# Forgetting attention: 64 moving value columns on stationary probabilities, scaling after the product, outputs transposed a pair of heads at a time

## The chip, the cores and the metric

One NeuronCore of a Trainium2 chip runs the whole program. The metric is the device time of one execution in microseconds (us). A run's span is the part of it that the hardware profiler covers.

## The reference, cut to what matters

The program is a stack of three blocks on 512 tokens of width 1024, in float32. The change touches one mixer of the third block, the forgetting attention (eight heads of 64 columns, four blocks of 128 queries) and the order of the work around it:

```python
logits = einsum('bhqd,bhkd->bhqk', q[:, :, q0:q1], k[:, :, :q1]) * scale      # q1 = q0 + 128
logits = logits + cum[:, :, q0:q1, None] - cum[:, :, None, :q1]
logits = where(kpos[None, :] <= qpos[:, None], logits, NEG_INF)
p = softmax(logits, axis=-1)
outs.append(einsum('bhqk,bhkd->bhqd', p, v[:, :, :q1]))
...
y = concatenate([rms_norm_3(y_a, gnorm_a_g), rms_norm_3(y_b, gnorm_b_g)], axis=-1)
return y @ w_out
```

y_b is the attention's output, y_a that of a gating unit which is computed before. A feed-forward network with its own normalisation follows.

## The kernel before, in words

Every engine has its own hand-written instruction list; they meet at semaphores only. Activations lie feature-major: 128 features on the partitions, 512 tokens along the free axis. Weights come in panels of 2048 columns through two slots (SyncE loads them at L241, ScalarE casts the high part at L1050, GpSimd computes the low part at L284). An exact product of a 128 x 128 weight tile with 512 tokens is three matmuls (L314 to L316).

The attention stage runs over 32 tiles v. Tile v is head w = v // 4 and query block j = v % 4, so it has j + 1 key blocks of 128. Two heads make a pair p. In iteration v TensorE does, in this order (L990 to L1010):

- the scores of tile v + 1, into PSUM bank 2 or 3 (`fox_score`, L963, L964, L966);
- filler: a share of the query and key projection of the next pair (`fox_panel`, tiles 0 to 22; none where (v + 1) % 8 is 7), in tile 6 the sums of squares of y_a (`gate_sums`, L983), and in tiles 24 to 31 one step each of the first two output tiles of the next matmul (`out_step`, L466, which issues L314 to L316);
- the transposes of tile v's probabilities, 128 x 128 each, into bank 4 or 5 (L1007), after a wait for `pn_ready`;
- the value products of tile v - 1 (`fox_values`, L975): FV, 64 columns of a head, is stationary and 128 transposed probabilities move. The result is feature-major, lands on partitions 0 to 63 or 64 to 127 of bank 6 or 7, and one bank collects a pair of heads. Each float32 product is two matmul instructions, 160 for the stage.

VectorE makes the softmax (`fox_softmax`): row maximum (L2510), its negative multiple (L2512), then a wait for ScalarE's exponential, the reciprocal of the row sum (L2514), and the scaling of the whole row of probabilities (L2516), which signals `pn_ready`. ScalarE computes the exponential with its row sum (L1044), and copies the transposed probabilities out of PSUM (L1693), which signals `pt_ready`. Once a pair is done VectorE copies 128 x 512 to YB (`fox_out`, L2520), and ScalarE squares it (L1044).

At the end TensorE adds the squares of y_b (L983; three products, then the values of tile 31, then the fourth), ScalarE takes the root, VectorE the reciprocal (L2524), then y_b is scaled and split (L2546, L1699, L2551), and TensorE goes on with the output matmul (L314).

Banks 0 and 1 are given out in turn: `take()` on TensorE waits until the consumer of the tile two takes earlier has freed its bank (`a_free0`, `a_free1`); ScalarE and VectorE count the same tiles, with `skip()` for those that the other one reads.

Of the kernel before, what the change touches and what calls it, by code (L numbers as in the profile page):

```python
# [12 lines left out]
ALU = mybir.AluOpType  # L13
# [3 lines left out]
P = 128  # L17
# [3 lines left out]
NQ = S // P  # L21
# [71 lines left out]
def build(nc, x_in, p_in, par_in, con_in, hot_in, rows_in, sguw_in, w_in, ada_in, rel_tmp, out, stage):  # L93
    with ExitStack() as ctx:
# [126 lines left out]
        STAT = a(64)  # L221

# [73 lines left out]
        def _(pe):  # L296
# [671 lines left out]
            def fox_values(v):  # L968
                w, j = divmod(v, NQ)
                p, e = divmod(w, 2)  # L970
                pe.wait_ge(sem("pt_ready"), n["att"] + v + 1)
                if p >= 2:
                    pe.wait_ge(sem("fo_read"), p - 1)
                for kb in range(j + 1):
                    m = nc.tensor.matmul(PS[64 * e:64 * e + 64, 6 + p % 2, P * j:P * (j + 1)], FV[:, kb, 64 * w:64 * w + 64],  # L975
                                         PT_[:, v % 2, P * kb:P * (kb + 1)], start=kb == 0, stop=kb == j, skip_group_check=True)
                if j == NQ - 1:
                    m.then_inc(sem("o_ready"), 1)
# [11 lines left out]
            for v in range(FOX_TILES):  # L990
                j = v % NQ
                if v + 1 < FOX_TILES:
                    fox_score(v + 1)
                fox_panel(v)
                if v == 6:
                    gate_sums(0, range(4), take()).then_inc(sem("a_done"), 1)
                if v >= FOX_TILES - 8:
                    e, k = divmod(v - FOX_TILES + 8, 4)
                    if k == 0:
                        if e == 0:  # L1000
                            open_panel(G_OUT4)
                        ob[e] = take()
                    out_step(G_OUT4, (YH, YL), "gy_ready", P * e, ob[e], k)
                pe.wait_ge(sem("pn_ready"), n["att"] + v + 1)
                pe.wait_ge(sem("pt_ready"), n["att"] + v - 1)
                for kb in range(j + 1):
                    m = nc.tensor.transpose(PS[:, 4 + v % 2, P * kb:P * (kb + 1)], PB_[:, v % 2, P * kb:P * (kb + 1)], IDENT)  # L1007
                m.then_inc(sem("ptr_ready"), 1)
                if v:
                    fox_values(v - 1)  # L1010
            pe.wait_ge(sem("fo_read"), 3)
            gate_sums(1, range(3), 6)
            fox_values(FOX_TILES - 1)
            gate_sums(1, (3,), 6).then_inc(sem("gsum_ready"), 1)
# [24 lines left out]
        def _(act):  # L1039
# [626 lines left out]
            def gate_root(q):  # L1666
                if q:
                    act.wait_ge(sem("gsum_ready"), 1)
                    f(LNB[:, 1, :], psb(6), ACT.Sqrt, scale=1.0 / 512, bias=par("eps"))
# [8 lines left out]
            for v in range(FOX_TILES):  # L1678
# [3 lines left out]
                fox_panel(v)  # L1682
                if 2 <= v < 6:
                    act.wait_ge(sem("ya_ready"), 1)
                    gate_square(0, v - 2, YA)
                if v == 6:
                    gate_root(0)
                if v >= 8 and v % 8 == 1:
# [30 lines left out]
        def _(dve):  # L1719
# [787 lines left out]
            def fox_softmax(v):  # L2507
# [5 lines left out]
                dve.wait_ge(sem("pe_exp"), n["att"] + v + 1)  # L2513
                nc.vector.reciprocal(COLS[:, 4 + j:5 + j], COLS[:, j:j + 1])  # L2514
                dve.drain()
                ts(PB_[:, v % 2, 0:P * (j + 1)], PB_[:, v % 2, 0:P * (j + 1)], COLS[:, 4 + j:5 + j], None, ALU.mult).then_inc(sem("pn_ready"), 1)  # L2516

            def fox_out(p):
                dve.wait_ge(sem("o_ready"), MLA_HEADS + 2 * p + 2)
                nc.vector.tensor_copy(YB[:, p, :], psb(6 + p % 2)).then_inc(sem("fo_read"), 1)  # L2520
# [7 lines left out]
            fox_softmax(0)  # L2528
            for v in range(FOX_TILES):
# [4 lines left out]
                if v and v % 8 == 0:  # L2534
                    fox_out(v // 8 - 1)
                if 8 < v < 13:
# [3 lines left out]
                    split(YA[:, k, :], k, "gy_ready")  # L2540
            fox_out(3)
            skip(2 * 4 - 2 + 1)
# [205 lines left out]
```

## Time and profile before

| what | value |
|---|---|
| three runs | 2630.51, 2633.14, 2635.91 us; median 2633.14 us |
| profiled execution | 2636.3 us, its span 2634.2 us, mean granted TensorE clock 0.97 |
| TensorE matmul busy | 2480.3 us, 94% of the span |
| VectorE, ScalarE, GpSimd busy | 1342.9, 1024.2, 1009.3 us |
| attention stage | about 2052.7 to 2176.6 us from the span's start |

Busy time of PE counts a matmul from its start to the modelled end of its pipeline, so neighbouring matmuls overlap in it; the distance from one start to the next is what a matmul costs in a dense row. PEld is TensorE's weight load. A row of the timeline has start, duration, engine, line, operation, output and inputs, shape, how many instructions were merged into it, and in brackets the idle time of the engine before it with what ended it.

### The profile page before, as it was taken

Reading aid. Unit: us, or ns where it says so; the run is one execution under the profiler, and the core shown is the slowest. Engines: PE = TensorE matmul, PEld = TensorE weight load, DVE = VectorE, ACT = ScalarE, POOL = GpSimd, SP = SyncE. Lnnn points to the kernel's source line nnn. Section 1 sums busy time; section 2 is a strip of 40 time slices with the busy share of each in tenths; the row PEclk is TensorE's granted clock in tenths of the full one; section 3 lists DMA queues with packets and bytes.
Section 4 is the critical chain, followed back from the end, with each engine's and each line's share of the span. In section 5 each row is a group of like instructions: output and inputs, shape, how many; then the busy total and the mean of one; then the engine's idle time right before and its main releaser. Section 6 shows DMA issues by size and latency. Waiting matters only on the chain.

```text
span 2634.2 us, 31252 instructions
## 1 busy us (share of the span) xinstructions
PE 2480.3 (94%) x11706; PEld 1988.1 (75%) x11706; DVE 1342.9 (51%) x1877; ACT 1024.2 (39%) x1327; POOL 1009.3 (38%) x758
## 2 busy tenths in 40 slices
PE   6999899899999899998998899999989998999999
PEld 5887677688887678766767678888869656688886
DVE  6456667866667661444447762222373544522224
ACT  5445576422222543665446442222243433322222
POOL 3332244445554443222443244444424104344442
PEclk8999999999999999999989999999989998999999
DMA  3221497222222122111221122222212102122221
GB/s 137 81 76 53 170 359 261 103 97 96 96 96 96 65 88 73 49 35 51 92 96 49 49 80 96 96 96 96 96 64 101 49 17 80 48 96 96 96 96 63
DMA packets 35813, 245.52 MB, mean 93 GB/s; under 512 B 3935, under 2 KB 3935, under 8 KB 7044
## 3 DMA queue, kind: packets, MB, share of 16 engines
q1 hardware_dynamic: 29952, 207.12, 22.1%
q10 hardware_dynamic: 5764, 37.06, 3.8%
q8 instruction: 66, 1.08, 0.2%
q14 instruction: 31, 0.25, 0.0%
HBM read 242.06 MB, written 2.11 MB: 93 GB/s over the span
## 4 chain that ended last, share of the span: by engine, by line
issue 55%; POOL 28%; PE 15%; DVE 1%; DVEq 0%; POOLq 0%; ACT 0%
POOL WL L284 28%; PE PS L314 5%; PE PS L316 5%; PE PS L315 5%; PE PS L1026 0%; PE PS L375 0%; DVE X L2421 0%; DVE ARENA L2416 0%; POOLq L288 0%; DVE ARENA L1764 0%; DVEq L2087 0%; DVEq L2420 0%; PE PS L380 0%; DVE ARENA L1739 0%; DVEq L1763 0%
## 5 line engine op out<-in xcount | busy, mean ns | idle before, releaser
L284 POOL TENSOR_TENSOR WL<-WT,WH 128x512 fp32r<-128x512 f32 x754 | 1009.1, 1370 | 1590.7 <-ACT WH L1050 1070.2
L314 PE MATMUL PS<-HH,WH 128*128 128x512 f32 x1568 | 624.9, 399 | 33.5 <-POOL WL L284 13.3
L315 PE MATMUL PS<-HL,WH 128*128 128x512 f32 x1568 | 616.7, 393 | 0.0
L316 PE MATMUL PS<-HH,WL 128*128 128x512 f32 x1568 | 616.5, 393 | 0.0
L1378 ACT CAST WH<-WT 128x2048 fp32r<-128x2048 f32 x90 | 172.1, 1912 | 605.5 <-PE PS L314 605.5
L314 PEld LDWEIGHTS PS<-HH,WH 128*128 128x128 f32 x1568 | 297.9, 190 | 113.6 <-POOL WL L284 15.0
L314 PE MATMUL PS<-YH,WH 128*128 128x512 f32 x840 | 333.8, 397 | 26.2 <-DVE ARENA L2343 7.0
L316 PEld LDWEIGHTS PS<-HH,WL 128*128 128x128 f32 x1568 | 298.0, 190 | 63.7
L315 PEld LDWEIGHTS PS<-HL,WH 128*128 128x128 f32 x1568 | 298.3, 190 | 59.5 <-issue 0.2
L315 PE MATMUL PS<-YL,WH 128*128 128x512 f32 x840 | 329.5, 392 | 0.0
L316 PE MATMUL PS<-YH,WL 128*128 128x512 f32 x840 | 329.4, 392 | 0.0
L1044 ACT ACTIVATE ARENA<-PS 128x512 f32<-128x512 f32 (+1 forms) x159 | 109.1, 691 | 351.7 <-PE PS L316 242.3
L1050 ACT CAST WH<-WT 128x2048 fp32r<-128x2048 f32 (+1 forms) x99 | 187.7, 1896 | 133.5 <-PE PS L314 102.9
L2118 DVE TENSOR_TENSOR ARENA<-PS,ARENA 128x512 f32<-128x512 f32 x44 | 30.4, 692 | 376.5 <-PE PS L316 376.5
L314 PEld LDWEIGHTS PS<-YH,WH 128*128 128x128 f32 x840 | 158.9, 189 | 70.8 <-DVE ARENA L2343 10.0
L1044 ACT ACTIVATE ARENA<-ARENA 128x512 f32<-128x512 f32 (+5 forms) x207 | 170.2, 835 | 100.4 <-DVEq L1780 26.9
L316 PEld LDWEIGHTS PS<-YH,WL 128*128 128x128 f32 x840 | 159.1, 189 | 33.6
L315 PEld LDWEIGHTS PS<-YL,WH 128*128 128x128 f32 x840 | 159.2, 190 | 31.3
L2146 DVE TENSOR_TENSOR ARENA<-PS,ARENA 128x512 f32<-128x512 f32 x176 | 121.3, 691 | 106.3 <-PE PS L316 104.4
L414 PE MATMUL PS<-HH,WH 128*128 128x512 f32 x240 | 102.0, 425 | 25.4 <-DVE HL L1751 19.2
L314 PE MATMUL PS<-WH,HH 128*128 128x256 f32 x384 | 112.1, 292 | 6.5 <-DVE HL L1773 4.4
L1044 ACT ACTIVATE ARENA<-PS,COLS 128x128 f32<-128x128 f32 (+3 forms) x102 | 57.5, 565 | 142.4 <-DVE COLS L2512 59.5
(305 smaller groups left out, 3370.0 us busy)
## 6 DMA issues: line engine op xcount, KB each, us to landing
WT<-weights SPq DMA_DIRECT2D x188, 1024.0 KB, 4.8
ARENA<-w_ada ACTq DMA_DIRECT2D x33, 1024.0 KB, 7.2
ARENA<-w_ada SPq DMA_DIRECT2D x3, 1024.0 KB, 7.7
X<-x_fm SPq DMA_DIRECT2D x4, 512.0 KB, 7.1
out_fm<-X SPq DMA_DIRECT2D x8, 256.0 KB, 2.1
ARENA<-rel_rows ACTq DMA_DIRECT2D x1, 1024.0 KB, 5.3
CON<-constants SPq DMA_DIRECT2D x1, 704.0 KB, 9.5
WT<-weights SPq DMA_DIRECT2D x1, 512.0 KB, 4.8
```

The lines of the kernel that those rows point to most:

```text
L284: i = nc.gpsimd.tensor_tensor(WL[s][:, e], WT[s][:, e], WH[s][:, e].bitcast(F32), ALU.subtract)
L314: i0 = nc.tensor.matmul(o, w[0], r[0], start=first, stop=False, skip_group_check=True)
L315: nc.tensor.matmul(o, w[0], r[1], start=False, stop=False, skip_group_check=True)
L316: i2 = nc.tensor.matmul(o, w[1], r[0], start=False, stop=last, skip_group_check=True)
L414: i0 = nc.tensor.matmul(psb(b), w[0], src[0][:, k, :], start=k == 0, stop=False, skip_group_check=True)
L1044: return nc.scalar.activation(o, i, fn, **kw)
L1050: nc.scalar.copy(WH[s][:, 0:width], WT[s][:, 0:width]).then_inc(sem("w_hi"), 1)
L1378: nc.scalar.copy(WH[s][:, :], WT[s][:, :]).then_inc(sem("w_hi"), 1)
L2118: free(tt(GT[:, q, :], psb(b), GE[:, q, :], ALU.mult), b)
L2146: tt(dst[:, j, :], psb(4 + j % 4), dst[:, j, :], ALU.add).then_inc(sem("b_read"), 1)
```

## The change

The value product turns round: the transposed probabilities (128 x 128) become stationary and FV's 64 columns move, so the result is token-major, in the tile's own 64 columns of bank 6 or 7. The probabilities are no longer scaled; each result (128 x 64) is scaled by VectorE while it leaves PSUM, into a new buffer OTF, and four transposes a pair (`fox_turn`) bring it back to feature-major, into bank 0 or 1, or bank 3 for the last pair. The transposes of the probabilities now wait for the exponential itself. The eight output steps move to tiles 26 to 29, two a tile. ScalarE's squares of a pair move from tiles 9, 17, 25 to 11, 19, 27; the sums of y_b's squares go to bank 2 and are awaited behind the last exponential.

```diff
--- before.py
+++ after.py
@@ -219,6 +219,7 @@
         PB_, PT_ = a.tiles(2), a.tiles(2)
         NCUM = YB[:, 2, :]
         STAT = a(64)
+        OTF = a.tiles(NQ, P)
 
         n_panels = NPANEL
         block = ctx.enter_context(nc.Block())
@@ -967,15 +968,21 @@
 
             def fox_values(v):
                 w, j = divmod(v, NQ)
-                p, e = divmod(w, 2)
+                c = P * j + 64 * (w % 2)
                 pe.wait_ge(sem("pt_ready"), n["att"] + v + 1)
-                if p >= 2:
-                    pe.wait_ge(sem("fo_read"), p - 1)
+                if v >= 2:
+                    pe.wait_ge(sem("fn_ready"), v - 1)
                 for kb in range(j + 1):
-                    m = nc.tensor.matmul(PS[64 * e:64 * e + 64, 6 + p % 2, P * j:P * (j + 1)], FV[:, kb, 64 * w:64 * w + 64],
-                                         PT_[:, v % 2, P * kb:P * (kb + 1)], start=kb == 0, stop=kb == j, skip_group_check=True)
-                if j == NQ - 1:
-                    m.then_inc(sem("o_ready"), 1)
+                    m = nc.tensor.matmul(PS[:, 6 + v % 2, c:c + 64], PT_[:, v % 2, P * kb:P * (kb + 1)], FV[:, kb, 64 * w:64 * w + 64],
+                                         start=kb == 0, stop=kb == j, skip_group_check=True)
+                m.then_inc(sem("fo_ready"), 1)
+
+            def fox_turn(p):
+                b = take() if p < 3 else 3
+                pe.wait_ge(sem("fn_ready"), 8 * (p + 1))
+                for t in range(NQ):
+                    m = nc.tensor.transpose(PS[:, b, P * t:P * (t + 1)], OTF[:, t, :], IDENT)
+                m.then_inc(sem("a_done" if p < 3 else "ft_ready"), 1)
 
             def gate_sums(q, ks, b):
                 for k in ks:
@@ -994,24 +1001,28 @@
                 fox_panel(v)
                 if v == 6:
                     gate_sums(0, range(4), take()).then_inc(sem("a_done"), 1)
-                if v >= FOX_TILES - 8:
-                    e, k = divmod(v - FOX_TILES + 8, 4)
+                if FOX_TILES - 6 <= v < FOX_TILES - 2:
+                    k = v - FOX_TILES + 6
                     if k == 0:
-                        if e == 0:
-                            open_panel(G_OUT4)
-                        ob[e] = take()
-                    out_step(G_OUT4, (YH, YL), "gy_ready", P * e, ob[e], k)
-                pe.wait_ge(sem("pn_ready"), n["att"] + v + 1)
+                        open_panel(G_OUT4)
+                        for e in range(2):
+                            ob[e] = take()
+                    for e in range(2):
+                        out_step(G_OUT4, (YH, YL), "gy_ready", P * e, ob[e], k)
+                pe.wait_ge(sem("pe_exp"), n["att"] + v + 1)
                 pe.wait_ge(sem("pt_ready"), n["att"] + v - 1)
                 for kb in range(j + 1):
                     m = nc.tensor.transpose(PS[:, 4 + v % 2, P * kb:P * (kb + 1)], PB_[:, v % 2, P * kb:P * (kb + 1)], IDENT)
                 m.then_inc(sem("ptr_ready"), 1)
                 if v:
                     fox_values(v - 1)
-            pe.wait_ge(sem("fo_read"), 3)
-            gate_sums(1, range(3), 6)
+                if v >= 9 and v % 8 == 1:
+                    fox_turn(v // 8 - 1)
+            pe.wait_ge(sem("pe_exp"), n["att"] + FOX_TILES)
+            gate_sums(1, range(3), 2)
             fox_values(FOX_TILES - 1)
-            gate_sums(1, (3,), 6).then_inc(sem("gsum_ready"), 1)
+            fox_turn(3)
+            gate_sums(1, (3,), 2).then_inc(sem("gsum_ready"), 1)
 
             for e in range(2):
                 for k in range(4, DT):
@@ -1666,7 +1677,7 @@
             def gate_root(q):
                 if q:
                     act.wait_ge(sem("gsum_ready"), 1)
-                    f(LNB[:, 1, :], psb(6), ACT.Sqrt, scale=1.0 / 512, bias=par("eps"))
+                    f(LNB[:, 1, :], psb(2), ACT.Sqrt, scale=1.0 / 512, bias=par("eps"))
                 else:
                     b = take()
                     free(f(LNB[:, 0, :], psb(b), ACT.Sqrt, scale=1.0 / 512, bias=par("eps")), b)
@@ -1680,12 +1691,14 @@
                 if v + 1 < FOX_TILES:
                     fox_exp(v + 1)
                 fox_panel(v)
+                if v >= 9 and v % 8 == 1:
+                    skip(1)
                 if 2 <= v < 6:
                     act.wait_ge(sem("ya_ready"), 1)
                     gate_square(0, v - 2, YA)
                 if v == 6:
                     gate_root(0)
-                if v >= 8 and v % 8 == 1:
+                if v >= 8 and v % 8 == 3:
                     p = v // 8 - 1
                     act.wait_ge(sem("fo_read"), p + 1)
                     gate_square(1, p, YB)
@@ -2510,14 +2523,25 @@
                 nc.vector.tensor_reduce(COLS[:, 20 + j:21 + j], PS[:, 2 + v % 2, 0:P * (j + 1)], AX.X, ALU.max)
                 dve.drain()
                 ts(COLS[:, 16 + j:17 + j], COLS[:, 20 + j:21 + j], -(FOX_D ** -0.5), None, ALU.mult).then_inc(sem("nm_ready"), 1)
-                dve.wait_ge(sem("pe_exp"), n["att"] + v + 1)
+
+            def fox_scale(v):
+                w, j = divmod(v, NQ)
+                c = 64 * (w % 2)
+                dve.wait_ge(sem("fo_ready"), v + 1)
                 nc.vector.reciprocal(COLS[:, 4 + j:5 + j], COLS[:, j:j + 1])
                 dve.drain()
-                ts(PB_[:, v % 2, 0:P * (j + 1)], PB_[:, v % 2, 0:P * (j + 1)], COLS[:, 4 + j:5 + j], None, ALU.mult).then_inc(sem("pn_ready"), 1)
+                ts(OTF[:, j, c:c + 64], PS[:, 6 + v % 2, P * j + c:P * j + c + 64], COLS[:, 4 + j:5 + j], None, ALU.mult).then_inc(sem("fn_ready"), 1)
 
             def fox_out(p):
-                dve.wait_ge(sem("o_ready"), MLA_HEADS + 2 * p + 2)
-                nc.vector.tensor_copy(YB[:, p, :], psb(6 + p % 2)).then_inc(sem("fo_read"), 1)
+                if p < 3:
+                    skip(p < 2)
+                    b = take()
+                    nc.vector.tensor_copy(YB[:, p, :], psb(b)).then_inc(sem("fo_read"), 1)
+                    dve.drain().then_inc(sem(f"a_free{b}"), 1)
+                    skip(p < 2)
+                else:
+                    dve.wait_ge(sem("ft_ready"), 1)
+                    nc.vector.tensor_copy(YB[:, p, :], psb(3)).then_inc(sem("fo_read"), 1)
 
             def gate_root(q):
                 dve.wait_ge(sem("groot_ready"), q + 1)
@@ -2526,20 +2550,24 @@
 
             n["att"] = NQ * MLA_HEADS
             fox_softmax(0)
+            skip(3)
             for v in range(FOX_TILES):
                 if v + 1 < FOX_TILES:
                     fox_softmax(v + 1)
                 if v == 7:
                     gate_root(0)
-                if v and v % 8 == 0:
+                if v >= 9 and v % 8 == 2:
                     fox_out(v // 8 - 1)
+                if v >= 2:
+                    fox_scale(v - 2)
                 if 8 < v < 13:
                     k = v - 9
                     stt(out=YA[:, k, :], in0=YA[:, k, :], scalar=par("gn_a", k), in1=LNB[:, 0, :], op0=ALU.mult, op1=ALU.mult)
                     dve.drain()
                     split(YA[:, k, :], k, "gy_ready")
+            fox_scale(FOX_TILES - 2)
+            fox_scale(FOX_TILES - 1)
             fox_out(3)
-            skip(2 * 4 - 2 + 1)
             gate_root(1)
             for k in range(5):
                 if k < 4:
```

## Rows read from the trace of the kernel before

**Rows 1.** Page of the profile, first part: busy time, share of span, instructions.
```profile
PE 2480.3 (94%) x11706; PEld 1988.1 (75%) x11706; DVE 1342.9 (51%) x1877; ACT 1024.2 (39%) x1327; POOL 1009.3 (38%) x758
```

**Rows 2.** Windows view of the attention stage: length, then each engine's busy time; clock, DMA.
```profile
2046.00:2170.00 124.00, 120.87 (x619) 80.23 (x618) 58.72 (x153) 50.45 (x119) 15.51 (x12) 1.00 0.09 32
```

**Rows 3.** Waits view, 2046 to 2175 us: waiter, releaser, total us, times, longest.
```profile
PEld PS L1007 <- DVE ARENA L2516: 2.9, 4, 1.1
...
PE PS L1007 <- DVE ARENA L2516: 1.6, 2, 0.9
```

**Rows 4.** Timeline of PE in a tile with three key blocks of values.
```profile
2098.74 0.60 PE L1007 MATMUL PS<-CON,ARENA 128*128 128x128 f32 x4
...
2099.27 0.87 PE L975 MATMUL PS<-ARENA 128*64 128x128 f32 x6
...
2100.07 0.70 PE L963 MATMUL PS<-ARENA 64*128 64x256 f32 x2
```

**Rows 5.** Timeline of PE in an earlier attention, with full-width stationary operands.
```profile
1423.97 0.60 PE L899 MATMUL PS<-CON,ARENA 128*128 128x128 f32 x4
...
1424.41 0.83 PE L867 MATMUL PS<-ARENA 128*128 128x128 f32 x6
...
1425.08 0.60 PE L856 MATMUL PS<-ARENA 128*128 128x256 f32 x2
```

**Rows 6.** Groups of the stage by form; then a timeline row of one-column products.
```profile
L975 PE MATMUL PS<-ARENA 128*64 128x128 f32 x110 | 16.7, 282 | 0.0
...
L975 PEld LDWEIGHTS PS<-ARENA 128*64 128x64 f32 x108 | 11.2, 136 | 4.7 <-issue 4.7
...
2218.99 3.63 PE L375 MATMUL PS<-CON,ARENA 128*128 128x1 f32 x32
```

**Rows 7.** Timeline of PE: a full-width product followed by one with 64 rows.
```profile
2052.14 0.39 PE L315 MATMUL PS<-HL,WH 128*128 128x512 f32 x1
...
2052.36 0.39 PE L316 MATMUL PS<-HH,WL 128*128 128x512 f32 x1
...
2052.68 0.48 PE L963 MATMUL PS<-ARENA 64*128 64x128 f32 x2
```

**Rows 8.** Timeline of PE at the stage's first tile.
```profile
2057.38 0.33 PE L1007 MATMUL PS<-CON,ARENA 128*128 128x128 f32 x1 [0.70 <-DVE ARENA L2516]
```

**Rows 9.** Timeline of PE, scores of tile 23 and its transposes.
```profile
2136.89 0.22 PE L966 MATMUL PS<-CONR 128*128 128x128 f32 x1
...
2139.70 0.66 PE L1007 MATMUL PS<-CON,ARENA 128*128 128x128 f32 x4 [0.89 <-DVE ARENA L2516]
```

**Rows 10.** Timeline from the end of tile 27's scores to its reciprocal.
```profile
2147.94 0.22 PE L966 MATMUL PS<-CONR 128*128 128x128 f32 x1
...
2148.20 0.69 DVE L2510 TENSOR_REDUCE COLS<-PS 128x1 f32<-128x512 f32 x1 [0.68 <-PE PS L966]
...
2148.97 0.15 DVE L2512 TENSOR_SCALAR COLS<-COLS 128x1 f32<-128x1 f32 x1
...
2149.96 0.16 DVE L2514 RECIPROCAL COLS<-COLS 128x1 f32<-128x1 f32 x1 [0.84 <-ACT ARENA L1044]
```

**Rows 11.** Timeline of the stage's end.
```profile
2163.57 2.84 PE L983 MATMUL PS<-ARENA,CON 128*128 128x512 f32 x6
...
2166.34 1.09 PE L975 MATMUL PS<-ARENA 128*64 128x128 f32 x8
...
2167.46 0.69 DVE L2520 COPY ARENA<-PS 128x512 f32<-128x512 f32 x1 [5.34 <-PE PS L975]
...
2176.55 0.80 PE L314 MATMUL PS<-YH,WH 128*128 128x512 f32 x1 [6.56 <-DVE YL L2551]
```

**Rows 12.** Groups by form, VectorE: a scaling of 128 columns that reads PSUM.
```profile
L1875 DVE TENSOR_SCALAR ARENA<-PS,COLS 128x128 f32<-128x128 f32 x4 | 1.4, 342 | 0.0
```

**Rows 13.** Windows view around two stops of TensorE; the clock stands behind the busy times.
```profile
1574.00:1576.00 2.00, 1.58 (x4) 0.79 (x4) 2.00 (x2) 0.47 (x1) 2.00 (x2) 0.56 0.04 8
...
2176.00:2180.00 4.00, 3.45 (x7) 2.17 (x8) 3.72 (x6) 2.35 (x4) 0.00 (x0) 0.50 0.00 0
```

## The prediction

> **What bounds the kernel now.** I read the page's busy times first: TensorE's matmuls stand at 94% of the span, the next engine at 51% [rows 1]. The windows view says the same of the attention stage alone: 120.87 of 124 us on PE, 58.72 on DVE, at full clock [rows 2]. So a microsecond is won here only where PE's own list gets shorter or a wait of PE goes. The waits view names what DVE's scaling of the probabilities costs PE: 4.5 us over six transposes [rows 3], mostly at the first tile (0.70 us) and tile 23 (0.89 us), where no filler lies between scores and transposes [rows 8, 9]. Everywhere else the projection of the next pair covers the softmax. DVE and ACT have slack, so what leaves DVE is worth nothing by itself. Last comes the end of the stage, a chain through all engines in which every operation counts [rows 11].
>
> **The products.** Start to start, a value matmul costs 0.11 us: six take 0.80 us to the next line, of which 0.60 is the row's length less its last matmul's own 0.27 [rows 4]. 128 float32 columns move in it, its stationary operand has 64 columns. After the change 64 columns move, but 128 are loaded. What a full load costs with next to nothing moving is in the one-column products: (3.63 - 0.25) / 31 = 0.109 us each [rows 6]. So the load takes the place of the stream as the limit and the 160 products cost the same: change 0. The Trainium skill's page "TensorE: Matmul & The Clock Gate", section "LDWEIGHTS (loading the stationary operand)", gives a load its columns / 1.2 GHz, 107 ns for 128, which is the row's 0.109 us. Its section "Back-to-back issue gap" has a matmul's gap as N / 2.4 + 2.5 ns, which with 64 columns for 128 would nearly halve these products; that is the third rival below.
>
> **The switches of tile width.** What does change is the way in and out. From four transposes to a 64-wide product takes 0.53 us, that is 0.44 + 0.09; inside the six the first step is about 0.05 us longer than the others; out to the scores (64 rows) takes 0.20 where a step is 0.11 [rows 4]. In the earlier attention both operands are full width: transposes to product 0.44, six products to the next line 0.67, not 0.80 [rows 5]. So the load runs ahead there and doesn't here. The way out stays, as the next operand still has 64 rows: a full-width product before it shows 0.32 us against 0.22 [rows 7]. The change saves 0.09 + 0.05 a tile for certain if the load is what differs, and up to 0.05 more as the last stream is half as long. 0.14 to 0.19, I take 0.165: 32 tiles, **-5.3 us** (bounds -6.1, and 0 if the cause is another).
>
> **The wait for the scaling.** The transposes wait for the exponential only. Tile 0: -0.9 (the 0.70 us stop and the restart behind it) [rows 8]. Tile 23: the exponential is there 2.02 us after the last score matmul [rows 10], so at 2138.95 in place of 2139.70: -0.75 [rows 9]. Elsewhere about -0.2 in all. Together **-1.85 us**; bounds -1.6 and -4.5 [rows 3].
>
> **fox_turn.** Four transposes at 0.11 [rows 4] plus a switch: 0.48 us for each of the first three, **+1.45**. Turns 0 and 1 stand behind projection steps; their condition, the scale of tile v - 2, is met 1.65 us after the scores, PE is there after 1.93: no wait. Turn 2, in tile 25, has no filler any more: PE has 0.5 us of work after the scores and waits: **+1.15**.
>
> **Bank wait in tile 26.** PE takes both output banks before the first step. The second is the one that turn 2 filled; DVE frees it with the copy of pair 2, which stands behind the maximum of tile 27. Scores end; 0.26, 0.69, 0.08, 0.15 to the negative maximum [rows 10], then the copy of 0.69 [rows 11] and 0.1 of drain: PE stands for **+2.0 us** with transposes and values of its own queued behind the wait, ACT behind those. Bounds: 1.3 (copy and half the reduction hidden) and 2.3.
>
> **Output steps.** The work is the same (eight steps, paired, -0.1). Tiles 24, 25, 30 and 31 lose their cover. 24 has its exponential early enough. Tile 31's chain of 2.02 us [rows 10] meets 0.9 us of PE work: **+1.1**, where before it was 0.04. The panel is opened two tiles later; the next cast of ACT stands behind the stage's end in its list, so POOL and SP follow the end and not this step.
>
> **The end.** Before, the copy to YB starts 0.03 us after the last value product [rows 11]. Now come reciprocal 0.16, drain 0.08, a scaling of 64 columns out of PSUM (between 0.15, the smallest tensor_scalar, and 0.34 for 128 columns [rows 10, 12]; I take 0.28), 0.06 to PE, and four transposes of 0.66 after a stop [rows 9]: **+1.25**. The squares' way to the root, the reciprocal and the restart of PE are as before. Bank 2 for bank 6 costs nothing: its last reader is the exponential, long done.
>
> **On DVE and ACT.** DVE gets rid of 32 waits for the exponential and of scalings of up to 0.49 us, and gets a copy of 0.69 in tile 10, amid the splits of y_a; it comes out ahead, and hides under PE's projection. ACT's squares, two tiles later, follow a copy made a tile earlier: nothing. DMA: nothing.
>
> **Sum.** -5.3 - 1.85 + 1.45 + 1.15 + 2.0 - 0.1 + 1.1 + 1.25 = -0.3 us. The profiled execution took 2636.3 us with a span of 2634.2, so it would take 2636.0. It lies 3.2 above the median of the runs, 2633.14; off that the same step gives **2632.8 us**. A measurement of this kernel can tell a change of about 0.2%, 5.3 us, from none; so "same" is 2627.9 to 2638.4.
>
> **Rivals.**
> 1. *The clock falls in the thinned tiles.* Between turn 2 and the first output step, 5.2 us, PE would stand 3.15 and the products around it stream half as many columns. For: in an earlier stretch in which PE stood and ran by turns the clock fell to half with PE busy 1.58 of 2 us; at the stage's end it is at half after a stop of 6.56 us [rows 11, 13]. Against: the 0.89 us stop at tile 23 had no such effect [rows 2, 9]. Price: half the time spent at 1.2 GHz; a stretch of 3.4 to 5.3 us as behind the stage's end costs 1.7 to 2.7: 2634.5 to 2635.5.
> 2. *The other side: the gap around the value products isn't the width.* If it is the wait for `pt_ready` between the two kinds of work, or the scores' half rows, the -5.3 stays out: 2632.8 + 5.3 = 2638.1, slower. It decides above about 0.3 us lost of the 0.165 a tile combined with a fallen clock: with rival 1 on top 2640. Against it: the earlier attention has the same kind of wait between transposes and values and no gap [rows 5].
> 3. *Half the columns, half the time.* If the load ran beside the stream at its former pace, 160 products would save up to 0.055 each, 8.8 us: 2624.0. Against it: one column costs 0.109 [rows 6].
> 4. *It doesn't do what it says*: the transposes still wait as long, since the exponential is late itself. Then only the 1.85 is lost: 2634.7, inside the forecast's range.
>
> **Chances.** Forecast 0.45 (own range 2630.5 to 2635.5, with the scatter of a median), rival 1 0.30, rival 2 0.12, rival 3 0.05, rival 4 0.08. Rival 1 and 4 stay within 0.2%. Faster needs rival 3 or twice the saved switches: 0.06. Slower needs rival 2 with anything on top, or a clock at half up to the end of the stage (some 15 us of products, +7): 0.10. Same: 0.84. The range: leaving out rival 3 and the upper part of rival 2, 2628.5 to 2637.5.
>
> **What would show it.** Right: value products start 0.11 us apart, a group follows its transposes within 0.11 a transpose, and a regular tile is 0.15 to 0.2 us shorter; no wait of the transposes for DVE; PE standing about 2 us on a bank before the first output step and about 1 us before the turn in tile 25 and the transposes of tile 31; the copy to YB 1.25 us behind the last product. The stage as a whole would be as long as before. Wrong: products 0.055 apart; a gap of 0.09 still in front of them; a clock below 1.00 between the output steps; or another wait in tiles 9 to 12, where DVE has its most work.

## The result and the profile after

| kernel | runs | median us | range us |
|---|---|---|---|
| before | 12 | 2632.76 | 2630.51 to 2636.28 |
| changed | 12 | 2639.14 | 2635.45 to 2643.38 |

The ratio of the changed kernel to the one before is 1.0020, 95% interval 1.0012 to 1.0028: 3 to 7 us slower. Two later series on other occasions gave 1.0025 (1.0015 to 1.0035) and 1.0015 (1.0006 to 1.0024). The forecast was 2632.8 us and no change, with a range up to 2637.5; the 6.4 us between the medians are a little over the 5.3 that it set as the bound of no change. The profiled execution took 2639.0 us, span 2637.0, beside 2636.3 and 2634.2 before.

Lines moved: the scores are L964 to L967 now (L963 to L966 before), the value products L976 (L975), `fox_turn` L984, the sums of squares L990 (L983), the transposes of the probabilities L1015 (L1007), the output steps L315 to L317, the reciprocal L2531, the scaling L2533, the copies to YB L2539 (pairs 0 to 2) and L2544 (last pair).

First the windows view of the changed kernel, the whole attention stage and then the part from the turn of pair 2 on. Columns as in [rows 2]: length, busy time of PE, PEld, DVE, ACT, POOL with instruction counts, granted clock, DMA share, GB/s.

```profile
2046.00:2170.00 124.00, 117.92 (x624) 85.99 (x620) 51.39 (x153) 49.18 (x118) 15.44 (x12) 0.96 0.08 28
...
2137.00:2141.00 4.00, 2.99 (x13) 1.87 (x13) 1.09 (x5) 1.28 (x6) 0.00 (x0) 0.84 0.00 0
...
2141.00:2145.00 4.00, 2.27 (x4) 0.50 (x2) 1.48 (x4) 0.74 (x2) 0.00 (x0) 0.50 0.00 0
...
2145.00:2149.00 4.00, 3.88 (x13) 3.22 (x13) 0.41 (x2) 0.34 (x2) 0.00 (x0) 0.50 0.00 0
...
2149.00:2153.00 4.00, 4.00 (x23) 3.30 (x23) 0.80 (x4) 1.74 (x5) 0.00 (x0) 0.88 0.00 0
```

DVE did lose work, 51.39 us for 58.72 [rows 2]. But the granted clock's mean over the stage is 0.96 where it was 1.00, and from 2141 to 2149 it is 0.50, which is 1.2 GHz for 2.4. Here is the timeline of PE in that part.

```profile
2139.54 0.90 PE L984 MATMUL PS<-CON,ARENA 128*128 128x128 f32 x4 [1.01 <-DVE ARENA L2533]
...
2140.37 2.07 PE L964 MATMUL PS<-ARENA 64*128 64x512 f32 x2
...
2142.37 0.79 PE L965 MATMUL PS<-LBH 128*128 128x512 f32 x1
...
2142.96 0.31 PE L967 MATMUL PS<-CONR 128*128 128x128 f32 x1
...
2145.12 0.76 PE L315 MATMUL PS<-YH,WH 128*128 128x512 f32 x1 [1.86 <-DVEq L2540]
...
2145.69 0.63 PE L316 MATMUL PS<-YL,WH 128*128 128x512 f32 x1
...
2147.82 0.84 PE L1015 MATMUL PS<-CON,ARENA 128*128 128x128 f32 x3
...
2148.45 0.95 PE L976 MATMUL PS<-ARENA 128*128 128x64 f32 x4
```

The turn of pair 2 waits 1.01 us for its scaling; right behind it everything runs at half speed (the two score products of 512 columns last 2.07 us, 1.12 at full clock; the transposes x3 0.84, 0.49 at full clock). Then PE stands 1.86 us for the bank that the copy of pair 2 has to free (DVEq L2540 is VectorE's drain behind that copy, which gives the bank back). The regular tiles, in contrast, got shorter, as this timeline shows for a tile with four value blocks.

```profile
2098.76 0.27 PE L1015 MATMUL PS<-CON,ARENA 128*128 128x128 f32 x1
...
2098.86 1.00 PE L976 MATMUL PS<-ARENA 128*128 128x64 f32 x8
...
2099.80 0.59 PE L964 MATMUL PS<-ARENA 64*128 64x384 f32 x1
```

From one transpose to the products it is 0.10 us, and 0.94 from there to the scores; before, the same tile has 0.20 and 1.02. The timeline of PEld shows where the 0.10 in front comes from, first before, then in the changed kernel:

```profile
2102.62 0.85 PEld L975 LDWEIGHTS PS<-ARENA 128*64 128x64 f32 x8 [0.29 <-issue]
...
2098.76 0.97 PEld L976 LDWEIGHTS PS<-ARENA 128*128 128x128 f32 x8
```

Before, the first load of a value product starts with the product itself (both 2102.62), after 0.29 us without a load. Now it starts with the transpose in front (2098.76), 0.10 us ahead of its product.

Last the waits view of the changed kernel around the stage (2045 to 2180 us): waiter, releaser, total us, times, longest.

```profile
PE PS L315 <- DVEq L2540: 1.9, 1, 1.9
...
PE PS L984 <- DVE ARENA L2533: 1.6, 2, 1.0
...
PE PS L1015 <- ACT ARENA L1055: 1.4, 2, 1.1
```

No transpose waits for DVE's scaling any more, as against [rows 3, 9]; in its place stand the bank (1.9), the two turns that wait (1.0 and 0.6) and tile 31's exponential (1.1).

To compare traces I use one length, the **stage**: from the first score product to the restart of TensorE behind the last reciprocal. Before it is 2052.68 [rows 7] to 2176.55 [rows 11], 123.87 us. In the changed kernel it runs from

```profile
2051.55 0.48 PE L964 MATMUL PS<-ARENA 64*128 64x128 f32 x2
```

to

```profile
2178.68 0.79 PE L315 MATMUL PS<-YH,WH 128*128 128x512 f32 x1 [6.46 <-DVE YL L2579]
```

which is 127.13 us, 3.26 longer. What lies behind it is the same program in both, 457.65 us before and 458.32 after.

### The profile page after: what moved, and what is told of

The parts are those of the page before. It is cut to its first block, busy times and chain, and to the rows that moved or that the text cites. A ratio compares the mean times of both kernels' runs of the same rounds, so it can differ in the third digit from the quotient of the medians.

```text
span 2637.0 us, 31324 instructions
## 1 busy us (share of the span) xinstructions
PE 2479.0 (94%) x11722; PEld 1994.1 (76%) x11722; DVE 1333.3 (51%) x1877; ACT 1025.4 (39%) x1327; POOL 1009.7 (38%) x758
## 4 chain that ended last, share of the span: by engine, by line
issue 55%; POOL 28%; PE 15%; DVE 1%; DVEq 0%; POOLq 0%; ACT 0%; ACTq 0%
POOL WL L285 28%; PE PS L315 5%; PE PS L317 5%; PE PS L316 5%; PE PS L1037 0%; PE PS L376 0%; DVE ARENA L2429 0%; POOLq L289 0%; DVE X L2434 0%; DVEq L2100 0%; DVE ARENA L1777 0%; DVEq L2433 0%; PE PS L381 0%; DVE ARENA L1752 0%; POOLq L282 0%
## 5 line engine op out<-in xcount | busy, mean ns | idle before, releaser
L315 PE MATMUL PS<-HH,WH 128*128 128x512 f32 x1568 | 623.6, 398 | 34.0 <-DVE HL L1786 9.9
L317 PE MATMUL PS<-HH,WL 128*128 128x512 f32 x1568 | 615.8, 393 | 0.0
L315 PEld LDWEIGHTS PS<-HH,WH 128*128 128x128 f32 x1568 | 297.8, 190 | 112.6 <-DVE HL L1786 15.1
L315 PE MATMUL PS<-YH,WH 128*128 128x512 f32 x840 | 334.0, 398 | 28.1 <-DVE ARENA L2356 7.0
L317 PEld LDWEIGHTS PS<-HH,WL 128*128 128x128 f32 x1568 | 297.5, 190 | 63.6
L317 PE MATMUL PS<-YH,WL 128*128 128x512 f32 x840 | 329.8, 393 | 0.0
L315 PEld LDWEIGHTS PS<-YH,WH 128*128 128x128 f32 x840 | 159.2, 190 | 73.5 <-DVE ARENA L2356 10.0
L317 PEld LDWEIGHTS PS<-YH,WL 128*128 128x128 f32 x840 | 159.4, 190 | 33.8
L315 PE MATMUL PS<-WH,HH 128*128 128x256 f32 x384 | 112.5, 293 | 8.3 <-DVE HL L1786 4.4
```

The source lines that it names most:

```text
L315: i0 = nc.tensor.matmul(o, w[0], r[0], start=first, stop=False, skip_group_check=True)
L317: i2 = nc.tensor.matmul(o, w[1], r[0], start=False, stop=last, skip_group_check=True)
```

## The experiments

My theory after the result (theory 1 in the expectations): at full clock the change gains about what the prediction summed; the loss is a clock that falls in the tiles which the change has thinned, at the two stops, and stays down for some 10 us. The rival (theory 2): the new waits and the longer end are the loss, and the clock is chance. Every kernel ran beside the kernel before on its chip; "stage" is the length defined above in each one's trace.

### The changed kernel again (e0_after, e12_after) and the kernel before again (e6_before)

No edit in any of the three.

> The changed kernel itself, unedited, once more: a second trace and a second interval. Both theories: 5 to 8 us behind the kernel before. Theory 1 (the clock falls in the thinned tiles): again a stretch at half clock between the turn of pair 2 and the first output steps, some 9 us long. Theory 2 (the waits and the longer end are the loss, the clock is chance): the half clock is absent in this trace or much shorter, and the run is as late all the same.

> The changed kernel, unedited, a third trace and interval. Stage 127 to 128.5 with some 9 to 14 us at half clock ahead of its end, as in the first two; ratio 1.002 to 1.003. If the stage were near 122.5 here, the fall would be a matter of the execution and not of the kernel.

> The kernel before itself, unedited: a control. Ratio 1.000. Its stage, from the first score product to the restart of TensorE behind the attention, was 123.9 us in the first trace; 123 to 125 expected here, with clock at full up to the end of the stage. What lies in front of the stage and behind it should differ by a few us from trace to trace, as the granted clock falls at other places: if so, the part of the measured difference that the stage does not hold is such a scatter.

| label | ratio (95% interval) | stage us | behind the stage us |
|---|---|---|---|
| e0_after | 1.0025 (1.0015 to 1.0035) | 127.98 | 460.96 |
| e12_after | 1.0015 (1.0006 to 1.0024) | 128.02 | 461.02 |
| e6_before | 0.9993 (0.9984 to 1.0002) | 123.86 | 457.67 |

The stage repeats within 0.9 us for the changed kernel and 0.01 for the one before. In all three traces of the changed kernel the clock falls in tile 25 and comes back only behind the first output steps; windows of the third trace:

```profile
2134.00:2138.00 4.00, 3.05 (x20) 2.29 (x19) 2.00 (x8) 1.21 (x5) 0.00 (x0) 1.00 0.00 0
...
2138.00:2142.00 4.00, 3.66 (x8) 1.46 (x8) 0.24 (x1) 0.45 (x3) 0.00 (x0) 0.54 0.00 0
...
2142.00:2146.00 4.00, 2.42 (x6) 1.97 (x7) 1.65 (x5) 0.78 (x2) 0.00 (x0) 0.50 0.00 0
...
2146.00:2150.00 4.00, 4.00 (x16) 3.26 (x15) 0.61 (x4) 0.69 (x2) 0.00 (x0) 0.50 0.00 0
...
2150.00:2154.00 4.00, 4.00 (x20) 3.11 (x19) 0.19 (x1) 1.36 (x4) 0.00 (x0) 0.75 0.00 0
```

The time at 1.2 GHz adds up to 13.7 us here (3.7 of the second window, 4 and 4, 2 of the last); by the same reckoning it is 10.2 in the first trace and 13.7 in the second. So a fall at this place belongs to the kernel, though its length varies. The stage is 3.3, 4.1 and 4.2 us longer than before, and the whole by the ratios 5.3, 6.6 and 3.9. What is left, 2.0, 2.5 and -0.2 us, isn't explained: the same code in front of the stage and behind it differs by more than that from trace to trace, see the last section.

### Copy ahead of the maximum (e1_copy_first)

```diff
             for v in range(FOX_TILES):
+                if v >= 9 and v % 8 == 2:
+                    fox_out(v // 8 - 1)
                 if v + 1 < FOX_TILES:
                     fox_softmax(v + 1)
                 if v == 7:
                     gate_root(0)
-                if v >= 9 and v % 8 == 2:
-                    fox_out(v // 8 - 1)
```

> One order undone: VectorE copies pair p out of its bank before the maximum of the next tile, not behind it, so the bank is free while the scores of tile 27 still run. Theory 1: the 2 us stop goes and with it the fallen clock, together 4.5 to 6 us off the changed kernel, level with the kernel before or up to 1 us off it. Theory 2: the stop alone, 2 us off the changed kernel, 3 to 5 us behind the kernel before.

Measured: ratio 1.0013 (1.0004 to 1.0022), stage 125.42. The bank's stop is gone, but not the fall. Timeline and windows of PE in this kernel:

```profile
2134.67 0.82 PE L984 MATMUL PS<-CON,ARENA 128*128 128x128 f32 x4 [1.01 <-DVE ARENA L2533]
...
2135.42 2.07 PE L964 MATMUL PS<-ARENA 64*128 64x512 f32 x2
...
2138.12 0.73 PE L315 MATMUL PS<-YH,WH 128*128 128x512 f32 x1
```

```profile
2134.00:2138.00 4.00, 3.33 (x7) 1.45 (x8) 1.13 (x4) 0.93 (x3) 0.00 (x0) 0.62 0.00 0
...
2138.00:2142.00 4.00, 4.00 (x15) 3.30 (x13) 1.20 (x4) 1.11 (x3) 0.00 (x0) 0.53 0.00 0
```

The first output step follows the scores within 0.11 us, at half clock. I had expected the fall to go with the bank's stop, and that is wrong: with only the stop of 1.01 us in tile 25 the clock falls, for 6.8 us. The time fits neither number well (2 to 3 us off the changed kernel); the stage is 1.7 to 2.6 shorter. Without the bank's stop of 1.86 us and without the fall of some 5 it would be 7 shorter, so most of the fall is still in it, and the windows show where: there is a second one, behind the stop in tile 31, which is in every version of the changed kernel with thinned end tiles. The same stretch around that stop, here and in e8_fill (below):

```profile
2154.00:2158.00 4.00, 2.90 (x13) 2.48 (x13) 1.46 (x8) 1.73 (x4) 0.00 (x0) 0.68 0.00 0
...
2157.13:2161.13 4.00, 2.90 (x16) 1.98 (x16) 1.50 (x8) 1.74 (x4) 0.00 (x0) 1.00 0.00 0
```

The stop is 1.10 us in both, and PE is busy 2.90 us in both. Here the clock falls for another 3.4 us; in e8_fill, e11_fill_25 and the three traces of the changed kernel, with the same stop of 1.10 or 1.11 us, it does not. So a stop of this length doesn't settle by itself whether the clock falls.

### Idle time filled (e8_fill, e11_fill_25)

Both add products whose result is thrown away (bank 4 is overwritten by the next transposes); e11_fill_25 has the first hunk only.

```diff
             def fox_turn(p):
                 b = take() if p < 3 else 3
+                if p == 2:
+                    for k in range(4):
+                        nc.tensor.matmul(psb(4), IDENT_R, HH[:, k, :], start=True, stop=True, skip_group_check=True)
                 pe.wait_ge(sem("fn_ready"), 8 * (p + 1))
...
                     if k == 0:
                         open_panel(G_OUT4)
+                        for k in range(8):
+                            nc.tensor.matmul(psb(4), IDENT_R, HH[:, k, :], start=True, stop=True, skip_group_check=True)
+                        k = 0
                         for e in range(2):
                             ob[e] = take()
```

> The changed kernel with idle time of TensorE filled: four products of 512 columns, result thrown away, ahead of the wait for the turn of pair 2, and eight ahead of the wait for the output banks. They are as long as the two stops (0.9 and 1.8 us), so no wait gets shorter. Theory 1 (fallen clock costs 3.5 us): full clock up to the end of the stage, stage 3 to 4 us shorter than the changed kernel's 127.1 to 128.0, 2 to 3.5 us off its time. Theory 2 (the waits alone): the stage as long or longer.

> The changed kernel with the four products only, ahead of the wait for the turn of pair 2; the stop of 1.86 us at the output banks stays. It asks which stop lets the clock fall; with the bank's stop taken away and this one left (e1_copy_first) it fell. If it is the stop in tile 25: clock at full here, stage 122.5 to 123.5. If either is enough: half clock from the bank's stop on, stage 125 to 127.

| label | ratio (95% interval) | stage us |
|---|---|---|
| e8_fill | 1.0000 (0.9991 to 1.0009) | 122.43 |
| e11_fill_25 | 0.9998 (0.9989 to 1.0007) | 123.99 |

e8_fill has twelve matmuls of 512 columns more than the changed kernel and ends earlier. Its timeline at the bank (the products fill the wait, the first step starts where the copy lets it) and its windows:

```profile
2141.11 2.08 PE L1012 MATMUL PS<-HH,CONR 128*128 128x512 f32 x8
...
2142.15 0.68 DVE L2545 COPY ARENA<-PS 128x512 f32<-128x512 f32 x1
...
2143.03 0.41 PE L315 MATMUL PS<-YH,WH 128*128 128x512 f32 x1
```

```profile
2140.00:2144.00 4.00, 4.00 (x17) 2.61 (x16) 1.89 (x5) 0.78 (x2) 0.00 (x0) 1.00 0.00 0
...
2144.00:2148.00 4.00, 4.00 (x27) 3.38 (x25) 0.80 (x4) 1.46 (x5) 0.00 (x0) 1.00 0.01 4
...
2148.00:2152.00 4.00, 4.00 (x26) 3.23 (x25) 0.93 (x4) 1.41 (x4) 0.00 (x0) 1.00 0.00 0
```

Full clock here and on to the last sum of squares, and the stage is 4.7 to 5.6 us shorter than in the three traces of the changed kernel; the time is back at that of the kernel before (1.0000, where the changed kernel had 1.0015 to 1.0025). That is the price of the fall, shown by itself: work was added, not taken away. (In the first trace 0.7 of the 4.7 us lies at the stage's very end, where the last sum of squares, L990, ran at half clock, so the fall at tile 25 costs 4.0 us in that trace and 5.6 in the other two.) With the second stop left open, e11_fill_25, the clock falls there:

```profile
2136.00:2140.00 4.00, 2.56 (x10) 1.01 (x8) 1.61 (x4) 1.30 (x4) 0.00 (x0) 1.00 0.00 0
...
2140.00:2144.00 4.00, 3.58 (x13) 2.93 (x13) 0.56 (x3) 0.48 (x3) 0.00 (x0) 0.57 0.00 0
...
2144.00:2148.00 4.00, 4.00 (x24) 3.14 (x23) 0.80 (x4) 1.88 (x5) 0.00 (x0) 1.00 0.00 0
```

It falls later and is back after less than 4 us; the stage is 1.6 us longer than e8_fill's, the time the same. So each stop alone was followed by a fall, in one trace each: 3.4 us at half clock behind the bank's stop, 6.8 behind the turn's (e1_copy_first). Why the early one lasts longer is not shown.

### The moved steps alone (e5_steps_moved)

The kernel before with the changed kernel's placing of the output steps:

```diff
-                if v >= FOX_TILES - 8:
-                    e, k = divmod(v - FOX_TILES + 8, 4)
+                if FOX_TILES - 6 <= v < FOX_TILES - 2:
+                    k = v - FOX_TILES + 6
                     if k == 0:
-                        if e == 0:
-                            open_panel(G_OUT4)
-                        ob[e] = take()
-                    out_step(G_OUT4, (YH, YL), "gy_ready", P * e, ob[e], k)
+                        open_panel(G_OUT4)
+                        for e in range(2):
+                            ob[e] = take()
+                    for e in range(2):
+                        out_step(G_OUT4, (YH, YL), "gy_ready", P * e, ob[e], k)
```

> The kernel before with one part of the change: the eight output steps in tiles 26 to 29, two a tile. No turn, no bank wait. PE waits for the scaled probabilities in tiles 24, 25, 30 and 31, about 0.9 us in the tiles with four key blocks and less in the others, 1.5 to 2.5 us in all. Theory 1: the clock stays up, as the stops are short and apart, so 1.5 to 2.5 us behind the kernel before. Theory 2 has the same number; if thinning by itself lets the clock fall it is 4 us or more.

Measured: ratio 1.0008 (0.9999 to 1.0017), stage 125.13, 1.26 more than before. One wait is new, at tile 31:

```profile
2160.89 0.66 PE L1008 MATMUL PS<-CON,ARENA 128*128 128x128 f32 x4 [1.67 <-DVE ARENA L2517]
```

The clock stays up until the wait at the stage's end, behind this stop too. So the thinned tiles alone didn't bring it down here; but the value products still stream 128 columns in this kernel, and no run has thinned tiles and 64 columns without stops and without filling. What the narrower stream contributes is open. By the stage's length the placing costs 1.3 us, a little less than the 1.5 I had as the least; the stop is 1.67, so pairing the steps gives back some 0.4.

### The scaling left out (e4_no_scale) and the product turned by itself (e7_turned_only)

```diff
                 ts(COLS[:, 16 + j:17 + j], COLS[:, 20 + j:21 + j], -(FOX_D ** -0.5), None, ALU.mult).then_inc(sem("nm_ready"), 1)
-                dve.wait_ge(sem("pe_exp"), n["att"] + v + 1)
-                nc.vector.reciprocal(COLS[:, 4 + j:5 + j], COLS[:, j:j + 1])
-                dve.drain()
-                ts(PB_[:, v % 2, 0:P * (j + 1)], ..., COLS[:, 4 + j:5 + j], None, ALU.mult).then_inc(sem("pn_ready"), 1)
...
-                pe.wait_ge(sem("pn_ready"), n["att"] + v + 1)
+                pe.wait_ge(sem("pe_exp"), n["att"] + v + 1)
```

e7_turned_only has this and

```diff
-                    m = nc.tensor.matmul(PS[64 * e:64 * e + 64, 6 + p % 2, P * j:P * (j + 1)], FV[:, kb, 64 * w:64 * w + 64],
-                                         PT_[:, v % 2, P * kb:P * (kb + 1)], ...)
+                    m = nc.tensor.matmul(PS[:, 6 + p % 2, P * j + 64 * e:P * j + 64 * e + 64], PT_[:, v % 2, P * kb:P * (kb + 1)],
+                                         FV[:, kb, 64 * w:64 * w + 64], ...)
```

> The kernel before, in which the attention's probabilities are not scaled by the reciprocal of their row sum: the reciprocal and the scaling are left out on VectorE (the output of the attention is not normalised), and the transposes wait for the exponential. Everything else stays, so it measures the removed wait by itself. By my sum 1.85 us faster than the kernel before (1.6 to 4.5); nothing at tiles with a projection step.

> e4_no_scale with the value product turned round and nothing else: stationary 128 x 128 probabilities, 64 moving columns, results of a pair token-major in one bank. Neither the scaling nor the turning back is done, so the attention's output is left unscaled and untransposed. Width theory (the load of a full-width operand runs ahead, 64 columns do not; 0.165 us a tile): stage 5.3 us shorter than e4_no_scale's 121.7, so 116 to 117. Rival (the gap comes with the wait for the transposed probabilities): stage 121.7. Half-columns rival: 113 or less.

| label | ratio (95% interval) | stage us |
|---|---|---|
| e4_no_scale | 0.9999 (0.9990 to 1.0008) | 121.70 |
| e7_turned_only | 0.9969 (0.9957 to 0.9981) | 115.75 |

Without the scaling the stage is 2.17 us shorter; in the time that is within the interval, so only the stage shows it. Turning the product takes 5.95 us more off the stage, 0.186 a tile, and together they are 8.1 us by the stage and 8.2 by the ratio. One tile of e7_turned_only:

```profile
2095.21 0.27 PE L1007 MATMUL PS<-CON,ARENA 128*128 128x128 f32 x1
...
2095.32 1.00 PE L975 MATMUL PS<-ARENA 128*128 128x64 f32 x8
...
2096.25 0.91 PE L963 MATMUL PS<-ARENA 64*128 64x384 f32 x2
```

Eight products take 0.93 us to the next line, so they don't follow the width of the stream (that would be about half), and there is no gap in front. The wait for the transposed probabilities is the same in both kernels, so it isn't the cause of the gap: the width theory holds. The edit changes the stationary operand and the stream together; that the former closes the gap in front rests on the earlier attention [rows 5], which has 128 columns of both and no gap.

### A version with neither stop (e2_bank4, e3_bank4_end, e10_end_parts)

e2_bank4 is the changed kernel with e1's order on VectorE, the output steps back in tiles 24 to 31, one a tile, and the turns of pairs 0 to 2 in bank 4, so that they need no bank of the rotation:

```diff
             def fox_turn(p):
-                b = take() if p < 3 else 3
+                b = 4 if p < 3 else 3
...
-                m.then_inc(sem("a_done" if p < 3 else "ft_ready"), 1)
+                m.then_inc(sem("ft_ready"), 1)
...
                 pe.wait_ge(sem("pt_ready"), n["att"] + v - 1)
+                if v >= 9 and v % 8 == 2:
+                    pe.wait_ge(sem("fo_read"), v // 8)
```

e3_bank4_end adds:

```diff
-            gate_sums(1, range(3), 2)
+            gate_sums(1, (0,), 2)
             fox_values(FOX_TILES - 1)
+            gate_sums(1, (1, 2), 2)
             fox_turn(3)
```

e10_end_parts transposes three blocks of the last pair ahead of `gate_sums(1, (1, 2), 2)` into bank 3 and copies them under it; only the last block (bank 5, 128 columns) stands behind.

> The changed kernel with the turns of pairs 0 to 2 in PSUM bank 4 (free between the transposes of tiles 8p + 8 and 8p + 10), the copy of a pair ahead of the next maximum, and the eight output steps one a tile in tiles 24 to 31 as in the kernel before. Theory 1: no stop over 0.6 us before tile 31, clock at full up to the stage's end; against the changed kernel 7 to 9 us off, against the kernel before 1.5 to 3.5 us off (switches -5.3, scaling wait -1.85, turns +1.45, turn 2's rest of wait +0.5, end +1.25 = -4.0 at best). Theory 2: as far as the waits go, 3 to 4 us off the changed kernel.

> As e2_bank4, and at the stage's end TensorE does the value products of tile 31 behind the first of the three sums of squares, so that the other two (0.87 us) cover the scaling of tile 31 ahead of the last turn. Expected: another 0.6 to 0.8 us off e2_bank4; 2.5 to 4.5 us faster than the kernel before. If the end chain were not on the path it would change nothing.

> As e3_bank4_end, with the last pair brought back in two parts: three blocks are transposed and copied under the second and third sum of squares, only the last block's transpose and a copy of 128 columns stand behind the scaling of tile 31. Copy 0.69 to about 0.25 us and three transposes of 0.11 less: 0.7 us off e3_bank4_end, 3 to 5 us faster than the kernel before.

| label | ratio to the kernel before (95% interval) | median us, before beside it | stage us |
|---|---|---|---|
| e2_bank4 | 0.9990 (0.9981 to 0.9999) | 2632.05, 2634.66 | 118.71 |
| e3_bank4_end | 0.9984 (0.9975 to 0.9993) | 2628.46, 2634.66 | 117.91 |
| e10_end_parts | 0.9976 (0.9966 to 0.9987) | 2628.53, 2635.07 | 117.48 |

All three beat both kernels; the best is 6.3 us (3.4 to 9.0) faster than the one before. The stage is 5.2, 6.0 and 6.4 us shorter than before, 8.4 to 10.5 than the changed kernel's. In e2_bank4 the only stop ahead of the end that is over 0.1 us besides tile 23's 0.32 is the turn of pair 2:

```profile
2136.52 0.66 PE L984 MATMUL PS<-CON,ARENA 128*128 128x128 f32 x4 [0.17 <-DVE ARENA L2532]
```

At the end of e3_bank4_end the scaling of tile 31 lies under the sums, and the turn follows them at once:

```profile
2153.56 1.00 PE L976 MATMUL PS<-ARENA 128*128 128x64 f32 x8
...
2154.39 1.94 PE L990 MATMUL PS<-ARENA,CON 128*128 128x512 f32 x4
...
2154.84 0.28 DVE L2533 TENSOR_SCALAR ARENA<-PS,COLS 128x64 f32<-128x64 f32 x1
...
2156.17 0.60 PE L984 MATMUL PS<-CON,ARENA 128*128 128x128 f32 x4
...
2156.80 0.69 DVE L2537 COPY ARENA<-PS 128x512 f32<-128x512 f32 x1 [1.68 <-PE PS L984]
```

The step from e2 to e3 was forecast at 0.6 to 0.8 us and is 0.80 in the stage, that from e3 to e10 at 0.7 and is 0.43; in the time neither can be told from nothing. What makes these kernels faster is the clock and the missing waits together; they don't part the two.

## Why the prediction was wrong

The forecast's single terms, against the trace:

| term | forecast us | measured us | by |
|---|---|---|---|
| a product's cost | no change | no change (0.11 apart) | trace after |
| switches of tile width | -5.3 (0.165 a tile) | -5.95 (0.186) | e7_turned_only against e4_no_scale |
| wait for the scaling | -1.85 | -2.17 | e4_no_scale |
| wait of the turn of pair 2 | +1.15 | +1.01 | trace after |
| bank wait in tile 26 | +2.0 | +1.86 | trace after |
| tile 31 without cover | +1.1 | +1.11 | trace after |
| copy behind the last product | +1.25 | +1.28 (1.31 for 0.03) | trace after, below |
| three turns | +1.45 (0.48 each) | +1.35 (0.45 each) | trace after, two value products to the next scores: 0.71 with turn 0 between, 0.26 without |
| output steps paired | -0.1 | about -0.4 | e5_steps_moved, +1.26 with a stop of 1.67 |
| sum of the stage at full clock | -0.3 | -1.4 | e8_fill, 122.43 for 123.87 |
| fallen clock | 0, or +1.7 to +2.7 at 0.30 | +4.7 to +5.6 in three traces of three | changed kernel against e8_fill |

The single rows add up to -1.9 us where e8_fill has -1.4; half a microsecond is not placed.

The end, in the trace of the changed kernel: last products, scaling, turn, copy.

```profile
2166.57 1.00 PE L976 MATMUL PS<-ARENA 128*128 128x64 f32 x8
...
2167.85 0.28 DVE L2533 TENSOR_SCALAR ARENA<-PS,COLS 128x64 f32<-128x64 f32 x1
...
2168.19 0.66 PE L984 MATMUL PS<-CON,ARENA 128*128 128x128 f32 x4 [0.62 <-DVE ARENA L2533]
...
2168.88 0.69 DVE L2544 COPY ARENA<-PS 128x512 f32<-128x512 f32 x1 [0.75 <-PE PS L984]
```

**The step that failed: the sum has nothing for the fallen clock, and rival 1 has its chance and price too low.** The prediction named the place (turn 2 to the first output step), the idle time in it and the mechanism, but made full clock the likeliest case at 0.45 against 0.30, on the ground that the 0.89 us stop at tile 23 had done nothing. The term put at nothing measured +4.7 to +5.6 us. One row of a stop without a fall was too little to go by: among the stops of 0.9 to 1.9 us in these kernels there are some with a fall behind them and some without. The nearest row was the other one, [rows 13] at 1574, where short stops and work alternate, and it was at half clock. The price was wrong too: I took one stretch of 3.4 to 5.3 us, and it was 10.2 in the first trace and 13.7 in the second and third. That it lasts because the thinned tiles go on behind the stops is likely, but not shown.

One row was misread without harm. The 4.5 us of [rows 3], the bound of the wait for the scaling, adds PEld's wait to PE's, and both count the same stops; PE's own share is 1.6 us in two stops. e4_no_scale gives 2.17 for the whole.

**Rival 2** (no gain from the width) is refuted by e7_turned_only, **rival 3** (half the time for half the columns) by the same trace, and **rival 4** by the waits view: the one stop left at tile 23 fell from 0.89 to 0.32 us. (The formula behind rival 3 is given by the section of the Trainium skill's page "TensorE: Matmul & The Clock Gate" that the prediction names, "Back-to-back issue gap", for an isolated matmul; for a stream of loads and matmuls it says that both set the spacing, and this trace agrees, with 0.11 us a product.) The right side of my range ended at 2637.5; the median lies 1.6 us above it. With 5 us for the clock the same sum gives 2633.1 - 0.3 + 5 = 2637.8; the 1.3 us still missing are among what the stage doesn't explain.

The chain of waits was read right in each link. What was missing is that a stop on PE can have two prices, its own length and what it does to the clock; e8_fill separates them: filling 2.9 us of stops with useless work, shortening none, gave back some 5 us.

## What to carry to other kernels

Before thinning a stretch of TensorE's list, look at the stops that it leaves: even one stop of 1 to 2 us costs more than its length if the clock falls behind it, so give the fall a price in the sum, and take several traces, as it doesn't come at each such stop. Idle time can then be worth filling even with useless work. Turning a product so that the stationary operand has the full 128 columns pays through the gaps around each group (0.19 us here), even where the product itself gets no cheaper. An operation moved behind a product needs a place in each engine's order: the copy that frees a bank belongs ahead of work that waits for something later, and a last-minute scaling belongs under products which can be held back for it.

## What the runs showed of the hardware that was not expected

- Behind a stop of 1.01 us (e1_copy_first) or 1.86 us (e11_fill_25) in a stretch of short products the clock was at 1.2 GHz; with the same waits filled with matmuls of 512 columns it stayed at 2.4 GHz (e8_fill). Behind a stop of 0.89 us at tile 23 before [rows 9], and one of 1.67 at tile 31 of e5_steps_moved, it did not fall. The stop of 1.10 us at tile 31 had a fall behind it in e1_copy_first and none in five other traces with the same instructions around it.
- The load of a 64-column stationary operand did not run ahead of a full-width stream, that of a 128-column one did: it starts with its product before, and 0.10 us ahead of it after, and from the last transpose to the first product it is 0.20 against 0.10 us. The Trainium skill's page "TensorE: Matmul & The Clock Gate", section "Step-by-step: what each phase is for", lets a weight load be pulled ahead where row groups don't conflict or the load goes to the background weights. Both kinds of product here use all 128 rows, and only the load of 128 columns was ahead.
- Outside the stage the same code took 457.7 to 461.0 us from trace to trace, and the stage's start shifted by up to 6 us (2046.7 to 2052.7); the clock falls at other places there, too. Whether any of the changed kernel's loss lies there is open: its later two traces have 461.0 behind the stage, the first 458.3, the kernel before 457.7 twice, and the other kernels 457.8 to 459.9. In windows of 1 us the two traces with 461.0 spend 34.3 and 31.0 us at 1.2 GHz behind the stage, the first 24.8 and the kernel before 27.5 and 27.6; but e2_bank4, with 26.4, has 459.9, so the sum alone doesn't decide it.
